# Gate and up products with both activation parts in one 512-column matmul

**Profile.** One profiled execution on the slowest core, in us unless ns is written; L12 is line 12 of the kernel. 1 busy time (PEld: TensorE's weight loads), 2 busy tenths in 40 slices (PEclk: granted clock), 3 DMA queues, 4 the chain that ended last, 5 costly groups with the idle time before them and its releaser, 6 DMA issues.

```text
span 1116.6 us, 19494 instructions
## 1 busy us (share of the span) xinstructions
PE 1030.3 (92%) x7954; PEld 983.8 (88%) x7954; DVE 714.8 (64%) x1114; ACT 481.3 (43%) x691; POOL 79.4 (7%) x127
## 2 busy tenths in 40 slices
PE   4999899999988988899899999799988779999998
PEld 4999899999978986589899999799865679999998
DVE  4786677776786235946777777656854557455443
ACT  5344534334363123945444433336452345444341
POOL 5000000010100002410101000110000000000000
PEclk9999999999998956999999999899985799999999
DMA  9446477786644532015678677315422044556441
GB/s 297 166 154 231 165 257 246 251 271 217 227 139 151 177 125 75 1 39 189 207 265 288 232 232 244 113 41 172 159 84 76 0 151 153 178 199 201 140 148 38
DMA packets 124036, 186.99 MB, mean 167 GB/s; under 512 B 6216, under 2 KB 88264, under 8 KB 123848
## 3 DMA queue, kind: packets, MB, share of 16 engines
q1 hardware_dynamic: 116776, 159.82, 43.3%
q0 software_dynamic: 6912, 25.17, 6.7%
q10 hardware_dynamic: 288, 1.16, 0.3%
HBM read 185.09 MB, written 1.05 MB: 167 GB/s over the span
## 4 chain that ended last, share of the span: by engine, by line
PE 83%; DVE 9%; ACT 4%; issue 2%; POOL 1%; DVEq 0%; ACTq 0%; POOLq 0%
PE ps L1468 53%; PE ps L1537 15%; PE ps L1466 3%; PE ps L1594 2%; PE ps L1505 2%; ACT g_hi L608 1%; DVE g_lo L921 1%; DVE ada_acc L986 1%; DVE rstd L964 1%; PE ps L1637 1%; PE ps L1767 1%; DVE e_even L1253 1%; PE ps L1785 1%; PE ps L1746 1%; PE ps L1627 1%
## 5 line engine op out<-in xcount | busy, mean ns | idle before, releaser
L1468 PE MATMUL ps<-opa_hi,g_hi 128*128 128x256 f32 x1248 | 360.2, 289 | 35.4 <-POOL lstm_mask L549 14.9
L1468 PE MATMUL ps<-opa_lo,g_hi 128*128 128x256 f32 x1248 | 357.1, 286 | 0.0
L1468 PE MATMUL ps<-opa_hi,g_lo 128*128 128x256 f32 x1248 | 357.1, 286 | 0.0
L1468 PEld LDWEIGHTS ps<-opa_hi,g_hi 128*128 128x128 f32 x1248 | 242.9, 195 | 38.5 <-issue 20.5
L1468 PEld LDWEIGHTS ps<-opa_lo,g_hi 128*128 128x128 f32 x1248 | 242.8, 195 | 0.2
L1468 PEld LDWEIGHTS ps<-opa_hi,g_lo 128*128 128x128 f32 x1248 | 242.6, 194 | 0.0
L1018 DVE TENSOR_TENSOR g_lo<-g_raw,g_hi 128x2048 fp32r<-128x2048 f32 x58 | 133.0, 2293 | 77.4 <-ACT g_hi L672 77.4
L921 DVE TENSOR_TENSOR g_lo<-g_raw,g_hi 128x2048 fp32r<-128x2048 f32 x56 | 128.2, 2291 | 50.1 <-ACT g_hi L608 49.7
L608 ACT ACTIVATE g_hi<-g_raw 128x2048 fp32r<-128x2048 f32 x56 | 106.9, 1911 | 110.6 <-PE ps L1468 82.6
L1537 PE MATMUL ps<-hid_hi,d_hi 128*128 128x256 f32 x528 | 148.0, 280 | 5.4 <-issue 5.3
L1537 PE MATMUL ps<-hid_hi,d_lo 128*128 128x256 f32 x528 | 147.8, 280 | 0.0
(11 more groups left out here) (290 smaller groups left out, 1409.2 us busy)
## 6 DMA issues: line engine op xcount, KB each, us to landing
g_raw<-in_f_w_gu SPq DMA_DIRECT2D x44, 1024.0 KB, 9.1
ada_raw<-in_w_ada POOLq DMA_DIRECT2D x48, 512.0 KB, 5.1
d_raw<-in_f_w_down SPq DMA_DIRECT2D x22, 1024.0 KB, 5.2
g_raw<-in_w_in SPq DMA_DIRECT2D x14, 1024.0 KB, 7.6
g_raw<-in_w_gate SPq DMA_DIRECT2D x11, 1024.0 KB, 7.3
g_raw<-in_w_up SPq DMA_DIRECT2D x11, 1024.0 KB, 9.7
d_raw<-in_w_down SPq DMA_DIRECT2D x11, 1024.0 KB, 5.2
g_raw<-in_a_w_in SPq DMA_DIRECT2D x10, 1024.0 KB, 7.7
```

Of the source, the lines that this page charges most:

```text
L1468: mm = pe.matmul(pair(b)[:, a, :], wt[:, a * P:(a + 1) * P], xt, **st)
```

**Old kernel.**

- median of three runs: 1119.6 us
- the profiled execution's own time: 1118.36 us
- its span in the trace: 1116.6 us
- TensorE busy with products: 1030.3 us (92%), 7954 instructions
- VectorE busy: 714.8 us (64%), 1114 instructions
- ScalarE busy: 481.3 us (43%), 691 instructions
- share of the chain that ended last: PE 83%, DVE 9%, ACT 4%
- granted TensorE clock, mean: 0.942

**Task.**

```python
def swiglu(h, w_gu, w_down):
    g, u = jnp.split(h @ w_gu, 2, axis=-1)
    return (jax.nn.silu(g) * u) @ w_down

# first block, at the end of each of its two layers
h = h + swiglu(rms_norm(h, f_norm[layer]), f_w_gu[layer], f_w_down[layer])
```

**Change tried.** In the first two feed-forward stages the high and low parts of the activations stand side by side in one tile. The high weights meet both in one matmul of 512 moving columns, the low weights meet the high part in one of 256, so that one PSUM bank holds the sum of two products in its first half and the third in its second half. Gate and up take a bank each, so there are two pairs of banks in turn instead of four banks. ScalarE copies the second halves to SBUF, and VectorE adds them to the first halves before it scales. TensorE waits for that sum before it uses the pair again. The third stage keeps its form.

```diff
@@ buffers (opb likewise)
-    opa_hi = sb("opa_hi", [P, KT, T], F32R)
-    opa_lo = sb("opa_lo", [P, KT, T], F32R)
+    opa = sb("opa", [P, 2, KT, T], F32R)
+    opa_hi, opa_lo = opa[:, 0, :, :], opa[:, 1, :, :]
...
+    def wide_bank(g):
+        return 4 + 2 * (g % 2)
@@ ScalarE, step of ffn
                 if f < 2:
+                    b = wide_bank(g0 + r)
+                    act.wait_ge(g_done, s4 + (g0 + r + 1))
+                    if not first or d0 + r >= 2:
+                        act.wait_ge(hid_lo_made, s4 + (d0 + r - 1))
+                    act.activation(gu[:, r % 2, :, :], ps[:, b:b + 2, T:2 * T], ACT.Copy).then_inc(gu_copied, 1)
                     act.wait_ge(gu_made, s4 + (d0 + r + 1))
                     act.activation(g, g, ACT.Silu).then_inc(silu_made, 1)
@@ VectorE, step of ffn
                     dve.wait_ge(g_done, s4 + (g0 + r + 1))
-                    dve.tensor_tensor(gu[:, r % 2, :, :], pair(gbank(g0 + r)),
+                    b = wide_bank(g0 + r)
+                    dve.wait_ge(gu_copied, s4 + (d0 + r + 1))
+                    dve.tensor_tensor(gu[:, r % 2, :, :], ps[:, b:b + 2, 0:T], gu[:, r % 2, :, :],
+                                      ALU.add).then_inc(gu_summed, 1)
+                    dve.wait_ge(gu_summed, s4 + (d0 + r + 1))
+                    dve.tensor_tensor(gu[:, r % 2, :, :], gu[:, r % 2, :, :],
                                       rstd[:, :].unsqueeze(1).to_broadcast([P, 2, T]), ALU.mult).then_inc(gu_made, 1)
@@ TensorE
+        def wide_step(g, x, ready):
+
+            slot, b = g % 2, wide_bank(g)
+            for k in range(KT):
+                ready(k)
+                for a in range(2):
+                    o = pair(b + a)
+                    pe.matmul(o, g_hi[:, slot, k, a * P:(a + 1) * P], x[:, :, k, :], start=(k == 0), stop=False,
+                              skip_group_check=True)
+                    mm = pe.matmul(o[:, 0, :], g_lo[:, slot, k, a * P:(a + 1) * P], x[:, 0, k, :], start=False,
+                                   stop=(k == KT - 1), skip_group_check=True)
+            mm.then_inc(g_done, 1)
...
-                if s is None or s >= 2:
-                    pe.wait_ge(hid_made, i * 4 + (d0 + r - 1))
+                if f < 2:
+                    pe.wait_ge(gu_summed, i * 4 + (d0 + r + 1))
+                    wide_step(g0 + r + 2, both_parts, no_wait)
                 else:
-                    g_free(g0 + s + 2 - 4)
-                g_step(g0 + r + 2, hi, lo, no_wait, waited=True)
...
```

More of the change, by code:

```diff
@@ L175, in layer_kernel @@
     over_b = ExitStack()
-    opb_hi = sb("opb_hi", [P, KT, T], F32R, on=over_b)
-    opb_lo = sb("opb_lo", [P, KT, T], F32R, on=over_b)
+    opb = sb("opb", [P, 2, KT, T], F32R, on=over_b)
+    opb_hi, opb_lo = opb[:, 0, :, :], opb[:, 1, :, :]
     d_raw = sb("d_raw", [P, 2, 2, D], on=over_b)
@@ L242, in layer_kernel @@
     c_copied = sem("c_copied")
+    gu_copied, gu_summed = sem("gu_copied"), sem("gu_summed")
     gu_made, gate_scaled, k_copied, r_turned = sem("gu_made"), sem("gate_scaled"), sem("k_copied"), sem("r_turned")
@@ L1474, in g_free @@
                 if first <= g < first + FT:
-                    pe.wait_ge(hid_made, FT * f + g - first + 1)
+                    pe.wait_ge(hid_made, FT * f + (g - first + 1 if f == 2 else FT))
                     return
@@ L1520, in both_squares, with ffn @@
             mm.then_inc(ss_done, 1)
-        def ffn(f, norm, hi, lo, ready):
+        def ffn(f, norm, hi, lo, ready, both_parts=None):
             g0, d0 = FFNS[f], FT * f
@@ L1525, in ffn @@
                 sum_squares(norm)
-            g_step(g0, hi, lo, ready)
-            g_step(g0 + 1, hi, lo, no_wait)
-            if f < 2:
+                g_step(g0, hi, lo, ready)
+                g_step(g0 + 1, hi, lo, no_wait)
+            else:
+                for s in range(2):
+                    pe.wait_ge(g_hi_made, g0 + s + 1)
+                    pe.wait_ge(g_lo_made, g0 + s + 1)
+                    pe.wait_ge(g_evac, evacs(g0 - 3 + 2 * s))
+                    wide_step(g0 + s, both_parts, ready if s == 0 else no_wait)
                 sum_squares(norm)
@@ L1547, in both @@
                 pe.wait_ge(g_lo_made, i * 4 + (g0 + r + 3))
-                if s is None or s >= 2:
-                    pe.wait_ge(hid_made, i * 4 + (d0 + r - 1))
-                else:
-                    g_free(g0 + s + 2 - 4)
-                g_step(g0 + r + 2, hi, lo, no_wait, waited=True)
+                if f < 2:
+                    pe.wait_ge(gu_summed, i * 4 + (d0 + r + 1))
+                    wide_step(g0 + r + 2, both_parts, no_wait)
+                else:
+                    if s is None or s >= 2:
+                        pe.wait_ge(hid_made, i * 4 + (d0 + r - 1))
+                    else:
+                        g_free(g0 + s + 2 - 4)
+                    g_step(g0 + r + 2, hi, lo, no_wait, waited=True)
                 d_step(i, r, s)
@@ L1572, in _ @@
         if last_stage >= 2:
-            ffn(0, 1, opa_hi, opa_lo, a_filled("n1"))
+            ffn(0, 1, opa_hi, opa_lo, a_filled("n1"), opa)
         if last_stage >= 3:
@@ L1695, in _ @@
         if last_stage >= 4:
-            ffn(1, 3, opb_hi, opb_lo, filled(opb_made, B_FILL["n3"]))
+            ffn(1, 3, opb_hi, opb_lo, filled(opb_made, B_FILL["n3"]), opb)
         if last_stage >= 5:
```

**Predicted.** The prediction took VectorE's round, 8.8 us with the added pass, to set the step in the first two stages. 9.3 us plus 11.2 us made 20.5 us on 1119.6, forecast as 1140 us, range 1132 to 1147.

**Effect.** Slower: a run takes 1.9% more time than it did.

The changed kernel takes 1141.92 us (median of four runs, 1141.64 to 1142.45), beside 1121.7 us for the kernel before (four runs, 1116.67 to 1124.02). The ratio is 1.0187, with a 95% interval of 1.0147 to 1.0227: 20.2 us slower by the medians. The profiled execution took 1142.45 us, with a span of 1140.7 us.

A forecast was written before the change was run, and what follows sets the result against it.

The forecast's parts named there:

- TensorE keeps its columns: First two feed-forward stages: TensorE keeps 768 moving columns per weight tile pair and loses 16 of 72 weight loads a step.
- VectorE's round is longer than TensorE's step even if that gains nothing: First two stages: the added 0.7 us makes VectorE's round 8.8 us, against 8.56 us for TensorE's step.
- The rival: First two stages: TensorE sets the step, VectorE's pass hides, dropped loads return 12 ns each, 8 us, giving 1111 us.
- ScalarE's copy hides: First two stages: ScalarE's new 512-element copy can run in the time in which it already waits for VectorE.
- The forecast for the first stage: First feed-forward stage: 15.4 us of added passes, less 4.9 us idle and about 1.2 us of late waits, gives 9.3 us.
- for the second: Second feed-forward stage: 15.4 us of added passes, less 3.0 us idle and 1.2 us of late waits, gives 11.2 us.
- The extra pass: Each step of the first two stages: one more 128x512 VectorE add costs 0.7 us with hand-over, 15.4 us over 22.
- VectorE's idle time: Waiting the added passes use up, from 19 rounds of 8.10 us: 4.9 us in the first stage, 3.0 in the second.
- VectorE's wait for ScalarE's high part of the hidden values: Last rounds of the stage: about 1.2 of the 1.67 us wait is used up by the later VectorE.

**Why the prediction was right, and what its sum had off.**

**Main cause.** The change puts one more 128x512 VectorE pass in each of 44 steps, into a round of VectorE that was already almost as long as TensorE's step. VectorE's round was 8.10 us, and TensorE's step late in the stage was 8.59 us in the first stage and 8.47 us in the second; the pass costs 0.72 us from start to start and makes the round 8.83 us. From then on VectorE sets the pace. Shown by experiment: with the extra pass alone, in the kernel before and with its matmuls untouched, the kernel took 1142.22 us beside 1119.83 us before; the changed kernel takes 1141.92 us. With the sum alone taken out of the changed kernel, and the wide matmuls, ScalarE's copy and the paired banks left in, it took 1112.15 us.

**TensorE is not what slowed.** The forecast said that TensorE keeps its columns, loses 16 weight loads a step, and that VectorE's round is longer than TensorE's step even if that gains nothing. Without VectorE in the way the wide step measured 8.35 us in the first stage and 8.44 us in the second, beside 8.56 to 8.59 us and 8.47 us in the form before. The rival was that TensorE sets the step, VectorE's pass hides, and each dropped load gives back 12 ns, 8 us in all, for a time of about 1111 us. Its condition failed, and its price was too high: with VectorE's side work made light in both forms, so that the pass does hide, the wide form gained 3.4 us (1115.1 to 1111.73 us). A dropped load gave back (8.56 - 8.35) / 16 = 13 ns in the first stage and (8.47 - 8.44) / 16 = 2 ns in the second. The changed kernel without its sum took 1112.15 us, near the rival's 1111 us, but that is in part luck: its two stages were 5.7 and 2.2 us shorter than those of the kernel before (177.1 and 178.6 us), of which the shorter steps give about 19 x 0.24 = 4.6 us and 19 x 0.03 = 0.6 us. Where the rest comes from was not traced.

**ScalarE's copy hides.** It takes 0.58 us a step and ended before VectorE was ready for the sum in every round of the first stage from 135.77 us to 302.47 us: no round begins with a wait for it. ScalarE still idles 4.7 us a step for VectorE's scaling (205.1 us over 44 steps).

**The ledger by stage.** The forecast for the first stage was 9.3 us, for the second 11.2 us, together 20.5 us. The stages are measured from VectorE's first round to its first residual addition. The rows of the kernel before, with one of its short rounds, and then those of the changed kernel:

```profile
129.24 0.69 DVE L1007 TENSOR_TENSOR gu<-ps,rstd 128x512 f32<-128x512 f32 x1
...
158.98 0.68 DVE L1007 TENSOR_TENSOR gu<-ps,rstd 128x512 f32<-128x512 f32 x1
...
166.82 0.68 DVE L1007 TENSOR_TENSOR gu<-ps,rstd 128x512 f32<-128x512 f32 x1
...
525.23 0.69 DVE L1007 TENSOR_TENSOR gu<-ps,rstd 128x512 f32<-128x512 f32 x1
...
706.06 2.48 DVE L1060 TENSOR_TENSOR xres<-ps,xres 128x512 f32<-128x512 f32 x4
```

```profile
129.61 0.69 DVE L1018 TENSOR_TENSOR gu<-ps,gu 128x512 f32<-128x512 f32 x1
...
533.85 0.69 DVE L1018 TENSOR_TENSOR gu<-ps,gu 128x512 f32<-128x512 f32 x1
```

The first stage took 311.99 - 129.24 = 182.75 us before and 321.20 - 129.61 = 191.59 us after: 8.8 us more. The second took 706.06 - 525.23 = 180.83 us before and 725.44 - 533.85 = 191.59 us after: 10.8 us more, together 19.6 us. Two terms of the sum were off. The extra pass was taken as 0.70 us and measured 0.72 us (22 x 0.72 = 15.8 us a stage, not 15.4 us). VectorE's idle time was worked out with 8.10 us for all 19 rounds, but in four of them the first side operation is the cheaper one (0.48 us, not 0.75 us), and such a round takes 7.84 us (166.82 - 158.98). So the idle time was 158.86 - 15 x 8.10 - 4 x 7.84 = 6.0 us in the first stage, not 4.9 us, and 156.96 - 152.86 = 4.1 us in the second, not 3.0 us. VectorE's wait for ScalarE's high part of the hidden values in the last rounds gave back 1.67 - 0.48 = 1.2 us in the first stage, as the forecast put it. That gives 15.8 - 6.0 - 1.2 = 8.6 us and 15.8 - 4.1 - 1.2 = 10.5 us, 0.2 to 0.3 us under what the stages show. The two errors had opposite signs, so that the sum was off by less than the idle term alone.

**What lies outside the stages.** That 20.5 us met the measured 20.2 us is in part luck. The stages account for 19.6 us of it, and the 20.2 us rest on four runs of the kernel before that spread over 7.4 us. With the extra pass alone the kernel was 22.4 us slower than the kernel before, by the median of 13 runs on another chip. The two profiled executions differ by 1140.7 - 1116.6 = 24.1 us, 4.5 us more than the two stages give: 0.4 us more before the first round, 0.6 us less between the stages, and 4.7 us more from the first residual addition of the second stage to the end (415.3 beside 410.5 us). In that last stretch every kernel here issues the same work. It took 415.1 us with the extra pass alone, 412.4 us with the sum taken out, and 414.8 and 417.4 us in the two kernels with light side work. It is long also where VectorE is not late, so the 4.7 us can't be put down to the change; the profiled execution of the kernel before has the shortest of the six.

**The pass and the busy shares.** The extra pass measured 0.69 us by itself. The Trainium skill, page "VectorE: DVE Perf Modes", section "The TRN2 errata — SBUF-src ops pay a fixed extra latency per instruction", gives 691 ns for a float32 addition of two tensors at 512 elements a partition; the trace agrees. The Trainium skill, page "Perfetto Trace Analysis", section "Identifying the Most-Contended Engine", looks for the limiting engine by occupancy for VectorE and by the busy share of weight loads for TensorE. In the changed kernel from 200 to 270 us that gives 78% for VectorE (54.64 of 70 us) and 89% for weight loads (61.98 of 70 us), and yet VectorE's round sets the pace; the measurement decides, since the remaining 1.9 us of each round are waits for ScalarE (0.55 and 1.31 us), which belong to the round though VectorE isn't busy in them.

**What to carry to other kernels.**

Before work is moved from one engine to another, measure the receiving engine's whole round, from the start of an operation to its start in the next step while it has a backlog, with its waits on a third engine inside. If this round plus the new pass is longer than the step, the step is lengthened by the difference, whatever the first engine saves. Here VectorE was busy 72% of a stretch (50.26 of 70 us), and yet late in the first stage it had only 8.59 - 8.10 = 0.49 us a step to spare for a pass of 0.72 us. The same wide matmuls gained 3.4 us once 1.1 us a step of other VectorE work was gone, so look for room on the receiving engine first.

**What the runs showed of the hardware beyond the forecast.**

A late VectorE also lowers TensorE's clock at the end of the stage. TensorE waits 7.0 us for the last low down weights (d_lo) and then starts its last 24 products. TensorE's timeline of the changed kernel:

```profile
318.29 0.55 PE L1569 MATMUL ps<-hid_hi,d_hi 128*128 128x256 f32 x1 [7.00 <-DVE d_lo L981]
318.64 0.41 PE L1569 MATMUL ps<-hid_lo,d_hi 128*128 128x256 f32 x1
318.85 0.41 PE L1569 MATMUL ps<-hid_hi,d_lo 128*128 128x256 f32 x1
```

and the stretches around it, with the granted clock third from the right:

```profile
304.00:314.00 10.00, 7.29 (x58) 6.89 (x56) 7.76 (x10) 3.99 (x5) 1.20 (x2) 1.00 0.50 173
314.00:321.00 7.00, 2.71 (x13) 2.74 (x14) 5.27 (x8) 3.58 (x4) 0.97 (x2) 0.56 0.42 134
321.00:327.00 6.00, 5.77 (x46) 5.60 (x46) 6.00 (x14) 4.24 (x10) 0.72 (x1) 0.95 0.63 178
```

The granted clock is 0.56 in the stretch with the stop, and products of 256 columns start 0.213 us apart (318.85 - 318.64, 0.21 us), 256 columns at the lower of the two levels, 1.2 GHz; at the full clock they start 0.117 us apart. Before, TensorE stopped for 1.35 us at that place, and its granted clock was 1.00 from 305 to 318 us. In the first stage the low clock delays nothing: no residual addition waits for the products, as VectorE's own side work lasts until 321.20 us. In the second it shows a little. VectorE's timeline there:

```profile
725.44 2.00 DVE L1074 TENSOR_TENSOR xres<-ps,xres 128x512 f32<-128x512 f32 x3
728.02 0.69 DVE L1074 TENSOR_TENSOR xres<-ps,xres 128x512 f32<-128x512 f32 x1 [0.58 <-PE ps L1569]
```

All 24 products ran at the low level there, and the last residual addition waits 0.58 us for them; before it waited for nothing. The kernel with the extra pass alone shows the same 7.0 us stop, and a clock of 0.53 from 314 to 321 us. The Trainium skill, page "TensorE: Matmul & The Clock Gate", section "Part 1: The HAM clock gate", names the same two levels, 1.2 and 2.4 GHz, with idleness as the cause of the lower one; the trace agrees.

What joining two products saves was not the same in the two stages. These figures are from the two kernels with light side work, in which TensorE sets the pace at the full clock. In the first stage three gate or up products of 256 columns take 0.359 us together and the wide pair of 512 and 256 columns 0.347 us; their 768 columns need 0.320 us at 2.4 GHz. In the second stage it is 0.354 and 0.353 us. So the extra time is 13 ns for each matmul in both forms in the first stage, but in the second 11 ns in the narrow form and 16 ns in the wide one, which takes back nearly all that the 16 dropped loads save. The second stage reads its activations from another tile (opb instead of opa); what makes the difference was not tested.
